# A three-part change to a two-layer trunk: low weights on VectorE with head 7's projection moved, a final norm on token rows, and first blocks scaled ahead of a split

### What does this kernel compute?

```python
def rms_norm(x, g):
    xf = x.astype(jnp.float32)
    y = xf * lax.rsqrt(jnp.mean(xf * xf, axis=-1, keepdims=True) + EPS)
    return (y * g.astype(jnp.float32)).astype(x.dtype)
...
def stick_window_mixer(h, w_in, sinks, w_out):
    proj = h @ w_in                      # 1024 x 2304
    sq, sk, sv, wq, wk, wv = jnp.split(proj, cuts, axis=-1)
    o_sb = stick_breaking_attention(sq, sk, sv)               # 8 heads of 64
    o_sw = sliding_window_sink_attention(wq, wk, wv, sinks)   # 8 query heads, 2 key heads
    return jnp.concatenate([o_sb, o_sw], axis=-1) @ w_out
...
    for l in range(DEPTH):               # 2 layers
        mod = cond @ ada_w[l] + ada_b[l]
        sh1, sc1, g1, sh2, sc2, g2 = jnp.split(mod, 6, axis=-1)
        h = modulate(rms_norm(x, norm_mix_g[l]), sh1, sc1)
        y = stick_window_mixer(...) if l % 2 == 0 else hgrn2_mixer(...)
        x = x + g1[:, None, :] * y
        h = modulate(rms_norm(x, norm_ffn_g[l]), sh2, sc2)
        x = x + g2[:, None, :] * conv_ffn(h, ...)
    return rms_norm(x, final_g)
```

### Which lines change?

GpSimd's subtraction for the four first units goes to VectorE (`quad_split`). The four first units take other banks, and most of the key clearing moves behind them. The projection of the last window query unit moves from head 6 to head 7, and the window logits of heads 0 and 1 move behind head 7's running sums; head 2 has one unit less between `B` and `C`. The transposes of window head 7 move between parts of the output projection. Four matmuls that compute nothing are added ahead of the second half of the first units. The final norm no longer normalises before it transposes: blocks are scaled by `final_g`, the first four ahead of a weight split in the last down projection, and transposed to token rows; the sums of squares are one column for each token block, and the copies out of the banks scale by them.

```diff
     ("Q", 0), ("A", 0), ("T", 0), ("u", WV), ("B", 0), ("u", SQ + 1), ("T", 4), ("C", 0),
     ("A", 1), ("u", SK + 1), ("B", 1), ("u", SV + 1), ("C", 1),
-    ("A", 2), ("T", 1), ("u", WQ), ("B", 2), ("u", WQ + 1), ("C", 2),
+    ("A", 2), ("T", 1), ("u", WQ), ("B", 2), ("C", 2),
     ("A", 3), ("u", SQ + 2), ("B", 3), ("u", SK + 2), ("C", 3),
-    ("A", 4), ("u", SV + 2), ("B", 4), ("T", 2), ("u", WQ + 2), ("C", 4),
+    ("A", 4), ("u", SV + 2), ("B", 4), ("T", 2), ("u", WQ + 1), ("C", 4),
     ("A", 5), ("u", SQ + 3), ("B", 5), ("u", SK + 3), ("C", 5),
-    ("A", 6), ("u", SV + 3), ("B", 6), ("T", 3), ("u", WQ + 3), ("C", 6),
-    ("A", 7), ("L", 0), ("B", 7), ("C", 7),
+    ("A", 6), ("u", SV + 3), ("B", 6), ("T", 3), ("u", WQ + 2), ("C", 6),
+    ("A", 7), ("u", WQ + 3), ("B", 7), ("L", 0), ("L", 1), ("C", 7),
...
-HEAD_BLOCKS = [2, 2, 2, 2, 2, 2, 3, 3]
+HEAD_BLOCKS = [2, 2, 2, 2, 2, 3, 3, 2]
...
-        with ExitStack() as send:
-            out_nat = sb("out_nat", [P, TB, D], F32, send)
+        out_nat = ada_sum
+        fin_x = [ada_raw[:, dc // 2, 512 * (dc % 2):512 * (dc % 2) + 512] for dc in range(6)] + [h32[:, 0, :], h32[:, 1, :]]
...
-        quad_banks = [proj[0], proj[1], obank, zb[0]]
+        quad_banks = [zb[0], proj[0], proj[1], obank]
 
         out_banks = [proj[0], proj[1], zb[2], zb[3]]
         down_banks = [[zb[0], zb[1], zb[2], zb[3]], [proj[0], proj[1], zb[0], zb[1]]]
+        fin_banks = [[zb[2], zb[3], obank, misc], [proj[0], proj[1], zb[0], zb[1]]]
...
+            for i in range(TB - 1):
+                sp.wait_ge(fin_act, i + 1)
+                sp.wait_ge(fin_dve, i + 1)
+                sp.dma_start(out[0, i * P:(i + 1) * P, :], out_nat[:, i, :]).then_inc(out_done, 16)
+            sp.wait_ge(out_last, 16)
+            sp.wait_ge(out_done, 48)
...
-            for u in range(len(QUAD)):
-                pool.wait_ge(hi_done, u + 1)
-                hi, lo = (w_hi[:, u, :], w_lo[:, u, :]) if u < 2 else (quad_hi[u % 2], quad_lo[u % 2])
-                nc.gpsimd.tensor_tensor(lo, w_raw[:, u % 2, :], hi.bitcast(F32), ALU.subtract).then_inc(quad_low, 1)
...
+            act.wait_ge(fin_sum, 1)
+            nc.scalar.activation(fin_rstd[:, 0:TB], misc[:, 0:TB], ACT.Ln, bias=EPS, scale=1.0 / D).then_inc(fin_log, 1)
+            act.wait_ge(fin_log, 1)
+            nc.scalar.activation(fin_rstd[:, 0:TB], fin_rstd[:, 0:TB], ACT.Exp, scale=-0.5).then_inc(rstd_done, 1)
+            act.wait_ge(rstd_done, 4)
+            for i in range(TB):
+                src = fin_banks[0][i][:] if i < TB - 1 else out_nat[:, i, 0:512]
+                if i == 0:
+                    act.wait_ge(fin_full, 1)
+                nc.scalar.activation(out_nat[:, i, 0:512], src, ACT.Copy, scale=fin_rstd[:, i:i + 1]
+                                     ).then_inc(fin_act, 1)
+            act.wait_ge(fin_act, TB)
+            act.wait_ge(fin_dve, TB)
+            act.dma_start(out[0, (TB - 1) * P:TB * P, :], out_nat[:, TB - 1, :]).then_inc(out_last, 16)
...
+            def quad_split(u):
+                dve.wait_ge(hi_done, u + 1)
+                hi, lo = (w_hi[:, u, :], w_lo[:, u, :]) if u < 2 else (quad_hi[u % 2], quad_lo[u % 2])
+                nc.vector.tensor_tensor(lo, w_raw[:, u % 2, :], hi.bitcast(F32), ALU.subtract).then_inc(quad_low, 1)
...
+            quad_split(0)
             first_columns(0)
             first_low(0)
+            quad_split(1)
             first_block(1, 0)
             for dc in range(1, HALVES0):
                 first_low(dc)
...
+            quad_split(2)
             first_columns(1)
             first_low(HALVES0)
+            quad_split(3)
...
-            for hp in range(4):
-                nc.vector.memset(k_sb[HEAD:P, hp, :], 0.0).then_inc(k_clear, 1)
-                nc.vector.memset(k_odd[hp][0:HEAD, :], 0.0).then_inc(k_clear, 1)
+            def clear_keys(pairs_of_heads):
+                for hp in pairs_of_heads:
+                    nc.vector.memset(k_sb[HEAD:P, hp, :], 0.0).then_inc(k_clear, 1)
+                    nc.vector.memset(k_odd[hp][0:HEAD, :], 0.0).then_inc(k_clear, 1)
+
+            clear_keys(range(0, 1))
...
+                    clear_keys(range(1, 4))
...
-                    window_max(0)
-                    ada_blocks(1)
-                    window_norm(0)
-                    ada_blocks(HEAD_BLOCKS[SB_HEADS - 1] - 1)
+                    window_max(b)
+                    if b:
+                        window_norm(0)
...
+            window_norm(1)
             window_max(2)
+            split(U_OUT0 + 1, 1)
             window_copy(0)
-            window_norm(1)
...
+                def final_scale(dc):
+
+                    dve.wait_ge(x_new, 8 * n + dc + 1)
+                    nc.vector.tensor_scalar(fin_x[dc], xT[:, dc, :], fin_g[:, dc:dc + 1], None, ALU.mult
+                                            ).then_inc(fin_y, 1)
...
+                        if last and half:
+                            if q == 1:
+                                for d in range(dc - 1, dc + 1):
+                                    final_scale(d)
+                                    add_squares(n, d)
+                            elif q > 1:
+                                final_scale(dc)
+                        elif q:
...
+                    for dc in range(4):
+                        final_scale(dc)
                 split(u0 + HALF + 2, 1)
...
+                dve.wait_ge(fin_full, 2 + i)
+                nc.vector.tensor_scalar(out_nat[:, i, 512:D], fin_banks[1][i][:], fin_rstd[:, i:i + 1], None,
+                                        ALU.mult).then_inc(fin_dve, 1)
...
+            pe.wait_ge(x_new, 6)
+            keep_clock(zb[3], 4)
...
-                        tile_in(QUAD[u % 2])
+                        tile_in(QUAD[1 + u % 2])
...
-                        else:
-                            tile_in(WK)
...
-                    window_logits(0)
+                    if b:
+                        pe.wait_ge(wt_done, 4 * SB_HEADS)
+                    window_logits(b)
...
-            window_logits(1)
             window_logits(2)
             window_transposes(0)
             for h in range(1, SW_HEADS):
-                window_transposes(h)
-                window_values(h - 1)
-                if h + 2 < SW_HEADS:
-                    window_logits(h + 2)
-
-            unit_pair(U_OUT0, h_base["o0"], range(0, 2))
+                if h < SW_HEADS - 1:
+                    window_transposes(h)
+                    window_values(h - 1)
+                    if h + 2 < SW_HEADS:
+                        window_logits(h + 2)
+                else:
+                    window_values(h - 1)
+                    unit_pair(U_OUT0, h_base["o0"], range(0, 2))
+                    window_transposes(h)
+
+            unit_pair(U_OUT0, h_base["o0"], range(2, 4))
             window_values(SW_HEADS - 1)
-            unit_pair(U_OUT0, h_base["o0"], range(2, DC - 1))
+            unit_pair(U_OUT0, h_base["o0"], range(4, DC - 1))
...
+                        if layer and banks is down_banks[1] and (q, part) == (3, 1):
+                            pe.wait_ge(ss_done, 5 * n)
+                            final_sums(sumsq[:], True)
...
+                def final_sums(src, first=False):
+                    if first:
+                        misc_wait("fin")
+                        pe.wait_ge(misc_free, MISC_AT["fin"] + 1)
+                    for i in range(TB):
+                        last = mm(misc[:, i:i + 1], src[:, i * P:(i + 1) * P], ones[:, 0:1], start=first and i == 0)
+                    return last
...
+                def final_transposes(part, blocks, dcs):
+                    for i in blocks:
+                        for dc in dcs:
+                            at = (dc % 4) * P
+                            last = nc.tensor.transpose(fin_banks[part][i][:, at:at + P],
+                                                       fin_x[dc][:, i * P:(i + 1) * P], ident)
+                    return last
...
+                if layer:
+                    pe.wait_ge(fin_y, 4)
+                    pe.wait_ge(gap_free, 2)
+                    misc_wait("fin")
+                    final_transposes(0, range(TB - 1), range(4)).then_inc(fin_full, 1)
+                    final_transposes(0, range(TB - 1, TB), range(4)).then_inc(misc_full, 1)
...
-                norm_sum(n)
+                if not layer:
+                    norm_sum(n)
+                    return
+                pe.wait_ge(sq_done, 8 * (n - 1) + 7)
+                final_sums(square[:, 0, :])
+                pe.wait_ge(fin_y, 6)
+                final_transposes(1, range(2), range(4, 6))
+                pe.wait_ge(sq_done, 8 * n)
+                final_sums(square[:, 1, :]).then_inc(fin_sum, 1)
+                pe.wait_ge(fin_y, DC)
+                for i in range(2):
+                    final_transposes(1, range(i, i + 1), range(6, DC)).then_inc(fin_full, 1)
+                for i in range(2, TB):
```

(44 more changed lines are left out.)

### Where does the old version spend its time?

The page is one execution under the profiler, slowest core; times in us unless marked ns, Lnnn a source line. Parts: engine busy times, 40 slices in busy tenths (PEclk is TensorE's granted clock), DMA queues, the critical chain, the costliest instruction groups (busy, mean ns, idle before and its releaser), DMA issues.

```text
span 1381.9 us, 17367 instructions
## 1 busy us (share of the span) xinstructions
PE 1334.5 (97%) x6251; PEld 1085.1 (79%) x6251; DVE 811.6 (59%) x1188; ACT 561.5 (41%) x840; POOL 57.4 (4%) x96
## 2 busy tenths in 40 slices
PE   6899998899999999999999999999999999999998
PEld 5677776686888888888868888887778888888785
DVE  5755447567665666445678777775765545552323
ACT  6465554334333333212155555553343333332213
POOL 2200000000000000000100000000000000000000
PEclk9999998999999999999999999999999999999999
DMA  9343341063455445455722222223523333332222
GB/s 348 112 141 95 104 137 46 1 184 89 141 149 150 137 143 146 143 178 174 236 78 77 76 64 75 62 76 106 169 77 91 95 103 91 96 101 92 89 94 76
DMA packets 191684, 160.38 MB, mean 116 GB/s; under 512 B 5271, under 2 KB 165224, under 8 KB 191634
## 3 DMA queue, kind: packets, MB, share of 16 engines
q1 hardware_dynamic: 179376, 116.87, 27.9%
q0 software_dynamic: 11856, 42.68, 10.3%
q10 hardware_dynamic: 402, 0.16, 0.0%
HBM read 157.59 MB, written 2.10 MB: 116 GB/s over the span
## 4 chain that ended last, share of the span: by engine, by line
PE 90%; DVE 6%; ACT 3%; issue 1%; DMA 0%; POOL 0%; DVEq 0%; ACTq 0%; POOLq 0%
PE proj L1554 60%; PE z L1554 22%; PE obank L1554 3%; PE misc L1554 3%; DVE ada_sum L1100 1%; DVE w_lo L1005 1%; DVE soft L1192 0%; DVE normed L1038 0%; DMA rstd<-ffn_conv_b 0%; DVE hT_lo L1044 0%; ACT w_hi L618 0%; PE z L2048 0%; ACT q_sb L738 0%; DVE xT L1369 0%; PE z L2026 0%
## 5 line engine op out<-in xcount | busy, mean ns | idle before, releaser
L1554 PE MATMUL proj<-hT_hi,w_hi 128*128 128x512 f32 x1112 | 441.9, 398 | 7.0 <-DVE hT_lo L1044 3.6
L1005 DVE TENSOR_TENSOR w_lo<-w_raw,w_hi 128x1024 fp32r<-128x1024 f32 x189 | 231.2, 1224 | 347.6 <-ACT w_hi L618 347.6
L1554 PE MATMUL proj<-hT_lo,w_hi 128*128 128x512 f32 x1112 | 434.1, 390 | 1.3 <-DVE hT_lo L1128 1.3
L1554 PE MATMUL proj<-hT_hi,w_lo 128*128 128x512 f32 x1112 | 434.2, 391 | 0.0
L618 ACT ACTIVATE w_hi<-w_raw 128x1024 fp32r<-128x1024 f32 x191 | 202.2, 1060 | 453.2 <-PE proj L1554 266.0
L1554 PEld LDWEIGHTS proj<-hT_hi,w_hi 128*128 128x128 f32 x1112 | 209.4, 188 | 58.7 <-DVE hT_lo L1044 6.8
L1554 PEld LDWEIGHTS proj<-hT_lo,w_hi 128*128 128x128 f32 x1112 | 209.5, 189 | 45.2 <-DVE hT_lo L1128 1.7
L1554 PEld LDWEIGHTS proj<-hT_hi,w_lo 128*128 128x128 f32 x1112 | 209.4, 188 | 44.4
L1554 PE MATMUL z<-gated_hi,w_hi 128*128 (+1 forms) x264 | 105.7, 400 | 0.1
L1554 PE MATMUL z<-gated_hi,w_lo 128*128 (+1 forms) x264 | 104.2, 395 | 0.0
L1554 PE MATMUL z<-gated_lo,w_hi 128*128 (+1 forms) x264 | 104.2, 395 | 0.0
(11 more groups left out here) (301 smaller groups left out, 1636.2 us busy)
## 6 DMA issues: line engine op xcount, KB each, us to landing
ada_raw<-ada_w POOLq DMA_DIRECT2D x80, 512.0 KB, 4.1
w_raw<-ffn_w_gate SPq DMA_DIRECT2D x44, 512.0 KB, 3.8
w_raw<-ffn_w_up SPq DMA_DIRECT2D x44, 512.0 KB, 3.9
w_raw<-ffn_w_down SPq DMA_DIRECT2D x44, 512.0 KB, 3.3
w_raw<-hg_w_in SPq DMA_DIRECT2D x32, 512.0 KB, 4.1
ada_first<-ada_w SPq DMA_DIRECT2D x16, 512.0 KB, 10.6
w_raw<-ab_w_in SPq DMA_DIRECT2D x14, 512.0 KB, 4.9
w_raw<-ab_w_out SPq DMA_DIRECT2D x8, 512.0 KB, 4.7
```

The lines of the kernel that those rows point to most:

```text
L1005: nc.vector.tensor_tensor(w_lo[:, slot, :], w_raw[:, slot, :], w_hi[:, slot, :].bitcast(F32), ALU.subtract).then_inc(lo_done, 1)
L1554: return nc.tensor.matmul(dst, weights_ap, moving, start=start, stop=stop, skip_group_check=True)
```

### How fast was the old version?

| what | value |
|---|---|
| time, median of 3 runs | 1384.71 us (1384.05 to 1384.78) |
| the profiled execution: its own time, and its span | 1383.8 us, 1381.9 us |
| TensorE busy | 1334.5 us, 97% |
| VectorE, ScalarE, GpSimd busy | 811.6, 561.5, 57.4 us |
| the chain that ended last, by engine | TensorE 90%, VectorE 6%, ScalarE 3% |
| VectorE low part of one unit (L1005), mean | 1224 ns |
| VectorE multiply-add on 128x1024 (L1144), mean | 1281 ns |
| TensorE in 40 to 60 us | 16.06 us busy, granted clock 0.83 |
| TensorE in 200 to 220 / 220 to 240 / 240 to 260 us | 15.65 / 17.15 / 14.17 us busy |
| granted clock in 212 to 216 us | 0.50 |

### What was predicted before the run?

TensorE, 97% busy, was taken to set the time, so only its idle stretches and low clock could be won back. Start 9, head 7 with the window heads 9 and tail 3 sum to 21 us: 1364 us, range 1357 to 1374.

### Faster or slower?

The edit saved 1.6% of the run time.

The changed kernel takes 1361.39 us, the median of four runs (1360.79 to 1363.58), against 1384.38 us for the kernel before on the same chip. The ratio is 0.9838, with a 95% interval of 0.9821 to 0.9855: 22 us faster. The profiled execution took 1363.58 us with a span of 1361.8 us; it is the longest of the four, at a granted clock of 0.988 where the other three had 0.991.

The account below looks back on a forecast made before the run.

Parts of the forecast that it names:

- The start: First units: column sums some 5 us earlier and about 1.5 us shorter, the 2.79 us wait for k_sw gone; together 9 us.
- Stick-breaking head 7: Around head 7: waits of 3.24 and 1.11 us filled, 5.49 and 4.01 us become about 3.4 and 2.4; 8 us.
- The window heads: Window heads: they start with head 1 ready and head 7's transposes no longer end the chain; an estimated 2 us more.
- The clock, which was not to fall without gaps: Around head 7: with no gap TensorE's clock should not fall, so 5.49 and 4.01 us become about 3.4 and 2.4.
- The prediction's slower case: Whole kernel: VectorE becomes the late engine and won gaps are waited out later, some 1393 us; chance of slower 0.03.
- The tail: Kernel's end: copies end 7 us earlier, transposes add 2.6 us to the down projection, stores crowd together; 3 us won.
- the 7 predicted: Tail: the copies should end 7 us earlier.
- the price inside the down projection: Last down projection: sixteen transposes, at 0.66 us for four, move into this busy stage and add 2.6 us.

### Why the total was right and two of its steps were not

The prediction was 1364 us, 21 us won (9 at the start, 9 around head 7 and the window heads, 3 at the tail), in a range of 1357 to 1374. The kernel took 1361.39 us, ratio 0.9838: 22 us won. The main cause is that TensorE waits less at the start: 10.0 us are won there by the traces. The rest is the order around head 7 and a faster stage that the prediction did not have, the down projections, through 128 bytes of padding. Taken out alone, the padding of the stage buffers is worth 6 us, the order around head 7 5.4, the subtraction of the four low weights on VectorE instead of GpSimd 4.4, the banks with the later key clearing 3.2, and the new final norm nothing that the total shows: 19 of the 22 us, each known to 3 or 4 us either way. The rest was not taken apart; the four matmuls added at the start, 1.0 us of TensorE in the trace, were not tried alone.

- **The start, 9 us predicted: right.** The traces show 10.0 us up to the first weight unit behind the four that run first. The reason held too: GpSimd's subtraction holds VectorE up. It does so for whole instructions: of the five multiply-adds that the prediction read as 2.15 us each, a mean, three took 1.28 us in the kernel before and two 3.32 and 3.18. With the subtraction put back on GpSimd, a four-column operation took 1.67 us instead of 0.16, and that unit came 5.0 us later. The Trainium skill, in "SBUF — State Buffer", "Who interferes with whom", says that VectorE and GpSimd share a pair of ports under an exclusive lock. The trace of that run agrees: VectorE's two held-up operations end at 27.6 and 30.2 us, GpSimd's subtractions at 27.6 and 29.9. With the banks and the clearing of before put back, TensorE waited 3.44 us for the window keys, and the unit came 4.75 us later.
- **Stick-breaking head 7, 8 us less 1.1 for the work that head 2 lost: right.** TensorE's waits of 3.24 us ahead of the running sums and 1.11 us ahead of the values went away, and 5.49 and 4.01 us became 2.93 and 2.37. By the values of window head 0 the traces had collected 7.3 us beyond those of the start, against the 6.9 of these two terms.
- **The window heads, an estimate of 2 us more: wrong.** The step that failed is that they would gain because head 1 is ready and head 7's transposes no longer end the chain. Their waits were not taken away but moved. The 2.53 us ahead of head 1's transposes became 0.32, and head 0's values now wait 2.63 us, as VectorE takes window head 2's maxima (1.66 us) and a weight's low part (1.22 us) ahead of the copy that they need; the 2.75 us ahead of head 7's transposes became 3.44 ahead of head 6's values. The clock, which was not to fall without gaps, fell behind one of these two waits or both in all six traces with the new order. Against the kernel with the old order put back alone, everything from head 2 to the norm behind the output projection won 5.2 to 6.8 us by the traces and 5.4 by the total (3.3 either way), not the 9 predicted for head 7 and the window heads together. The prediction's slower case had named this, won gaps that are waited out later.
- **The tail, 3 us predicted: wrong.** The copies ended 6.6 us earlier behind the last matmul, near the 7 predicted, and the stores behind the last copy need 5.0 us (1356.8 to 1361.8) at about 400 GB/s, where the kernel before needed 3.2: together 4.8 us won there, and 4.2 against the changed kernel with the final norm of before. The step that failed is the price inside the down projection, put at 2.6 us for the sixteen transposes alone. It was 4.0 us by the length of the stage, since two terms had been put at nothing: TensorE waits 2.05 us for the four scaled blocks, which stand in VectorE's order behind the low part of a weight, and the first column sums take 0.8. The transposes themselves took 1.7 us where the clock stayed at 1.00, and 3.1 in the trace of the changed kernel, where it fell behind that wait; there the stage paid 5.7. With the final norm of before the ratio is 0.9839 against 0.9838: nothing won that the total shows, with 4 us either way.
- **The padding, not in the prediction: 6 us missed.** The changed kernel also allocates 128 bytes ahead of its stage buffers. That moves the moving operands of the down projections, and their matmuls come on average every 0.2270 us instead of every 0.2327 at the same granted clock (1.00 from 1300 to 1340 us); 1056 of them make 6.0 us. Without it alone the kernel took 1366.21 us, and with half of it 1368.36.

That the sum came out near is luck: the 6 us that were missed replaced the 3 of the tail and the 3 to 4 that the order around head 7 and the window heads fell short.

### What carries over to other kernels?

Where TensorE is busy all the time, look at the spacing of its matmuls by stage, not only at its gaps: a stage whose matmuls lie 2.5% further apart at the same granted clock may have its moving operand at a bad place, and one allocation moves it. An order that fills one gap must be followed to the next engine's queue, as an operation put in front of the one TensorE waits for can cost its length there: here, by the trace, four maxima and a weight split (1.66 and 1.22 us) stand in a wait of 2.63 us; no run moved them. And work that is taken from the end into a stage that TensorE fills is paid in that stage; it wins only what it shortens behind the last matmul, which the stores then bound.

### What did the hardware show that was not expected?

The matmul pitch depends on where the moving operand begins. With 512 columns, at a granted clock of 1.00 from 1300 to 1340 us, it was 0.2267 us for most matmuls when the operand began, modulo 512 bytes, where the weights begin, 0.2333 us 64 bytes short of that, and 0.2324 us 128 bytes short, where other stretches of the down projections came to 0.2334.

The same idle time does not always cost the same clock at the same place. Behind the wait of 2.63 us fourteen matmuls took 3.22 us in one execution, 2.59 and 2.58 us in two and 1.71 us in three more. In those three the clock fell behind the next long wait instead, one of 3.44 us, and the fourteen matmuls there took 2.69 to 3.22 us; both groups together took 4.40 to 4.93 us in all six.
